# A hybrid decoder layer on eight cores: scatters, slots and row loads rearranged, and all expert weights loaded as float32 with no bf16 copies

### What is the reference?

```python
x   = layer_norm(x, ln_in_g, ln_in_b)
h   = x @ W_in + b_in                       # 1024 -> 2560
a   = a_val * sigmoid(a_gate)               # 4 x 128 columns
a   = silu(layer_norm(causal_depthwise_conv(a, 31 taps)))
s   = b_gate * causal_depthwise_conv(c_gate * v, 3 taps)
x   = LN1(ALPHA * x + concat(a, s) @ W_out + b_out)
# mixture of 16 experts in 4 groups: best group, then the two best of its 4 experts
y   = sum over the 2 chosen experts e:  w_e * (silu(x @ w_gate[e]) * (x @ w_up[e])) @ w_down[e]
r   = ALPHA * x + y
x   = LN2(r + sigmoid(r @ W_pg + b_pg) * (p @ W_pp))
```

### What does the change do?

- `COPIED` becomes empty. No bf16 copy of a weight is made in DRAM. Every expert's three loads (2 of gate and up, 1 of down) are casting loads of float32 that POOL issues: experts 0, 1, 2 together in slot (4, 0), experts 3 and 4 at the start of part m, expert n + 5 in the loop of `pool_m`, which waits for `gu(n)`. SP issues no weight load in part m.
- `weights_in` moves from the end of a POOL slot to its start.
- The scatters of tile tt - 2 are spread: `scatter(tt - 2, sl)` and `scatter_w(tt - 2, sl)` in slots 0 to 3, rather than all 12 in slot 0.
- The second half of `choose_b` becomes `choose_w` (the combine weights). In round 4 `choose_c(3)` comes ahead of it. `scatter_w` waits for its result.
- `xstat`, `rsx` and `xcast` go two slots later, the next input loads on SP from slot 5 to 7. At the start the identity's cast comes ahead of the first `xstat`.
- SP waits only for the row scatters before it loads the first row blocks, and for the weight scatters after that. The flag's store goes behind these loads.
- `pool_m` waits for `gu(1)` before it loads `pt`.

```diff
-COPIED = tuple(range(4, 16))
+COPIED = ()
...
-                    if cur and tt < 3 and 1 <= sl <= 4:
-                        xcast(tt + 1, sl - 1)
+                    if cur and tt < 3 and 3 <= sl <= 6:
+                        xcast(tt + 1, sl - 3)
...
                 done(v.tensor_tensor(b1_[:], b1_[:], c3(rk), ALU.add))
+
+            def choose_w(tt):
+
                 v.wait_ge(s["act"], at("act", ("tg", tt)))
...
-                    if cur and sl < 4 and tt < 3:
-                        xstat(tt + 1, sl)
+                    if cur and 2 <= sl <= 5 and tt < 3:
+                        xstat(tt + 1, sl - 2)
...
                     if prv and sl == 7:
                         choose_b(tt - 1)
-            choose_c(3)
+                        if tt == 4:
+                            choose_c(3)
+                        choose_w(tt - 1)
...
+                q.wait_ge(s["dve"], at("dve", ("cwv", tt)))
...
                 for sl in range(8):
+                    weights_in(q, tt, sl)
                     if prv and sl < 4:
...
-                    if cur and tt < 3 and sl < 4:
-                        rsx(tt + 1, sl)
+                    if cur and tt < 3 and 2 <= sl <= 5:
+                        rsx(tt + 1, sl - 2)
...
-                    if tt >= 2 and sl == 0:
-                        for j in range(4):
-                            scatter(tt - 2, j)
-                        for j in range(4):
-                            scatter_w(tt - 2, j)
-                    weights_in(q, tt, sl)
+                    if tt >= 2 and sl < 4:
+                        scatter(tt - 2, sl)
+                        scatter_w(tt - 2, sl)
...
-                    if tt < 2 and sl == 5:
+                    if tt < 2 and sl == 7:
...
         def weights_in(q, tt, sl):
 
-            k = (tt * 8 + sl - 8) // 2
-            if tt >= 1 and sl % 2 == 0 and k < len(COPIED):
-                n = COPIED[k]
-                q.dma_start(out=we_dram[ORD[n]], in_=w_e[ORD[n]]).then_inc(
-                    s["cp%d" % (n % 4)], up("cp%d" % (n % 4), n, 16))
-            n = {(4, 0): 0, (4, 4): 1, (4, 5): 2}.get((tt, sl))
-            if n is not None and n not in COPIED:
-                load_gu(q, n)
-                load_wd(q, n)
...
+            if (tt, sl) == (4, 0):
+                for n in range(3):
+                    if n not in COPIED:
+                        load_gu(q, n)
+                        load_wd(q, n)
...
+            q.wait_ge(s["pe"], at("pe", ("gu", 1, 3)))
             for g in range(4):
                 q.dma_start(out=pt[:, g * 4:g * 4 + 4, :],
...
             for k in range(4):
-                for a_ in "xab":
-                    sp.wait_ge(s["sc_%s%d" % (a_, k)], at("sc_%s%d" % (a_, k), 3))
+                sp.wait_ge(s["sc_x%d" % k], at("sc_x%d" % k, 3))
             sp.dma_start(out=xr[0:32, 3, :], in_=xs_dram[24 * 128:24 * 128 + 32, :]).then_inc(
                 s["ld_ovx"], up("ld_ovx", 0, 16))
             for i in range(3):
                 row(i)
+            for k in range(4):
+                sp.wait_ge(s["sc_a%d" % k], at("sc_a%d" % k, 3))
+                sp.wait_ge(s["sc_b%d" % k], at("sc_b%d" % k, 3))
```

More of the change, by code:

```diff
@@ L134, in build_nc @@
                 "st_zero ld_ovx ld_wpg ld_wpp ld_g2 st_acc ld_pt".split()
-        for stem, n in (("cp", 4), ("ld_w", 8), ("ld_xs", 4), ("ld_r", 4), ("st_x1", 4), ("rg", 2), ("sc_x", 4), ("sc_a", 4),
+        for stem, n in (("cp", 16), ("ld_w", 8), ("ld_xs", 4), ("ld_r", 4), ("st_x1", 4), ("rg", 2), ("sc_x", 4), ("sc_a", 4),
                         ("sc_b", 4), ("ld_gu", 5), ("ld_wd", 8), ("lc_gu", 5), ("lc_wd", 8), ("ld_cb", 3), ("ld_xr", 4), ("st_y", 4), ("ld_x1r", 3),
@@ L787, in choose_b @@
                                      ohg[:].unsqueeze(3).to_broadcast([128, 4, 4, 4]),
[L788 removed]
+                                     cmb[:].unsqueeze(2).to_broadcast([128, 4, 4, 4]), ALU.mult), ("cwv", tt))
             def choose_c(tt):
@@ L814, in dve_1 @@
             v.bn_aggr(mv_in[0:32, 16, :], sth[0:32, :, :]).then_inc(s["dve"], up("dve", "mvh"))
+            v.wait_ge(s["ld_pps"], at("ld_pps", 0))
+            v.tensor_copy(idb[:], idf[:]).then_inc(s["dve"], up("dve", "idb"))
             for j in range(4):
                 xstat(0, j)
-            v.wait_ge(s["ld_pps"], at("ld_pps", 0))
-            v.tensor_copy(idb[:], idf[:]).then_inc(s["dve"], up("dve", "idb"))
             v.memset(neg2[:], -1.0)
@@ L1036, in sp_1 @@
                                 s["ld_r%d" % j], up("ld_r%d" % j, tt, 16))
-            for n in range(5):
+            for n in range(3):
                 if n in COPIED:
@@ L1040, in sp_1 @@
                     load_wd(sp, n)
-            sp.wait_ge(s["dve"], at("dve", "fint"))
-            sp.dma_start(out=flags_dram[0:1, 0:1], in_=fint[0:1, 0:1]).then_inc(s["st_flag"], up("st_flag", 0, 16))
         X0, XR0, HID0, CB0, SG20, UT0, YO0, ACC0, WPG0, WPP0, GB20, PT0 = (
@@ L1260, in load_gu @@
             if n in COPIED:
-                eng.wait_ge(s["cp%d" % (n % 4)], at("cp%d" % (n % 4), n))
+                eng.wait_ge(s["cp%d" % n], at("cp%d" % n, n))
             for u in range(2):
@@ L1273, in weights_in @@
         def weights_in(q, tt, sl):
-            k = (tt * 8 + sl - 8) // 2
-            if tt >= 1 and sl % 2 == 0 and k < len(COPIED):
-                n = COPIED[k]
-                q.dma_start(out=we_dram[ORD[n]], in_=w_e[ORD[n]]).then_inc(
-                    s["cp%d" % (n % 4)], up("cp%d" % (n % 4), n, 16))
-            n = {(4, 0): 0, (4, 4): 1, (4, 5): 2}.get((tt, sl))
-            if n is not None and n not in COPIED:
-                load_gu(q, n)
-                load_wd(q, n)
+            for k in range(3 * len(COPIED)):
+                if tt * 8 + sl != 8 + k * 24 // (3 * len(COPIED)):
+                    continue
+                n, c0 = COPIED[k // 3], k % 3 * 2048
+                q.dma_start(out=we_dram[ORD[n]][:, c0:c0 + 2048].rearrange("p (a b) -> a p b", a=2),
+                            in_=w_e[ORD[n]][:, c0:c0 + 2048].rearrange("p (a b) -> a p b", a=2)).then_inc(
+                    s["cp%d" % n], up("cp%d" % n, n, 16))
+            if (tt, sl) == (4, 0):
+                for n in range(3):
+                    if n not in COPIED:
+                        load_gu(q, n)
+                        load_wd(q, n)
         def pool_m(q):
@@ L1338, in sp_m @@
             row(4)
+            for n in range(3, 5):
+                if n in COPIED:
+                    load_gu(sp, n)
+                    load_wd(sp, n)
+            sp.wait_ge(s["dve"], at("dve", "fint"))
+            sp.dma_start(out=flags_dram[0:1, 0:1], in_=fint[0:1, 0:1]).then_inc(s["st_flag"], up("st_flag", 0, 16))
             nrow = 5
```

### Where does the old version spend its time?

The page is one execution under the profiler, slowest core; times in us unless marked ns, Lnnn a source line. Parts: engine busy times, 40 slices in busy tenths (PEclk is TensorE's granted clock), DMA queues, the critical chain, the costliest instruction groups (busy, mean ns, idle before and its releaser), DMA issues.

```text
span 912.5 us, 13135 instructions; the slowest of 8 cores (889.4 to 912.5 us)
## 1 busy us (share of the span) xinstructions
PE 622.8 (68%) x3969; PEld 327.9 (36%) x3969; DVE 479.0 (52%) x952; ACT 302.9 (33%) x422; POOL 188.7 (21%) x271
## 2 busy tenths in 40 slices
PE   0527779968888498982881300589894899399890
PEld 0214443534435154451430300355441454144340
DVE  2527666855687256771676430143231233258998
ACT  1501253332515125140311300233231222369883
POOL 2205302300073000700026133000000000316423
PEclk9877989978898669986795555599986899699996
DMA  8792795799058860589505937586797972835733
GB/s 170 116 180 62 193 302 136 124 157 235 14 105 104 171 148 7 104 107 188 128 36 103 221 103 122 128 248 207 190 277 172 258 282 120 312 130 170 261 125 138
DMA packets 49681, 144.95 MB, mean 159 GB/s; under 512 B 14958, under 2 KB 17534, under 8 KB 48774
## 3 DMA queue, kind: packets, MB, share of 16 engines
q1 hardware_dynamic: 40342, 95.26, 33.6%
q0 software_dynamic: 9264, 48.78, 32.7%
HBM read 137.98 MB, written 58.96 MB: 216 GB/s over the span
## 4 chain that ended last, share of the span: by engine, by line
PE 30%; DMA 29%; DVE 17%; issue 9%; POOL 5%; ACT 4%; SPq 4%; DVEq 1%; ACTq 0%; POOLq 0%
DMA arena<-arena 11%; PE pb L1139 6%; DMA arena<-xs 6%; PE pb L1160 5%; PE pb L350 5%; DMA arena<-xslot_spill 5%; DMA arena<-cw_spill 4%; PE pb L1529 3%; PE pb L394 2%; SPq L993 2%; PE pb L373 2%; POOL cw_spill L925 2%; POOL cw_spill L921 2%; DVE arena L1620 1%; PE pb L1115 1%
## 5 line engine op out<-in xcount | busy, mean ns | idle before, releaser
L350 PE MATMUL pb<-arena 128*128 128x512 bf16 x640 | 164.6, 417 | 18.4 <-DVE arena L674 3.8
L350 PEld LDWEIGHTS pb<-arena 128*128 128x128 bf16 x640 | 65.2, 105 | 105.8 <-issue 49.9
L1139 PE MATMUL pb<-arena 128*128 128x416 bf16 x512 | 96.2, 348 | 0.0
L373 PE MATMUL pb<-arena 128*128 128x128 bf16 x576 | 50.5, 242 | 54.8 <-DMA arena<-arena 33.9
L1226 DVE TENSOR_TENSOR arena<-pb,arena 128x416 f32<-128x416 f32 x32 | 18.9, 591 | 103.2 <-DMA arena<-cw_spill 49.6
L1160 PE MATMUL pb<-arena 128*128 128x512 bf16 (+1 forms) x256 | 65.7, 413 | 6.8 <-DVE arena L1204 6.8
L1139 PEld LDWEIGHTS pb<-arena 128*128 128x128 bf16 x512 | 50.8, 100 | 44.0 <-issue 5.8
L394 PE MATMUL pb<-arena 128*128 128x512 bf16 x256 | 62.2, 386 | 4.5 <-issue 2.4
L1529 PE MATMUL pb<-arena 128*128 128x512 bf16 x256 | 61.8, 385 | 0.0
L373 PEld LDWEIGHTS pb<-arena 128*128 128x128 bf16 x576 | 38.5, 109 | 62.2 <-issue 57.7
L510 ACT ACTIVATE arena<-pb,pps 128x512 f32<-128x512 f32 x32 | 22.0, 687 | 82.9 <-PE pb L350 56.7
(11 more groups left out here) (237 smaller groups left out, 1096.8 us busy)
## 6 DMA issues: line engine op xcount, KB each, us to landing
we_spill<-w_e POOLq DMA_DIRECT2D x12, 1536.0 KB, 20.5
arena<-we_spill SPq DMA_DIRECT2D x36, 512.0 KB, 12.6
arena<-xs SPq DMA_DIRECT2D x32, 512.0 KB, 14.8
y_spill<-arena SPq DMA_DIRECT2D x24, 512.0 KB, 8.8
x_spill<-arena SPq DMA_DIRECT2D x16, 512.0 KB, 25.6
arena<-x_spill SPq DMA_DIRECT2D x16, 512.0 KB, 6.0
out<-arena SPq DMA_DIRECT2D x16, 512.0 KB, 2.9
xslot_spill<-arena SPq DMA_DIRECT2D x1, 6144.0 KB, 29.3
```

What stands on the lines that cost most here:

```text
L350: i_ = pe.matmul(b[:, :], slab[sl][:, dc, k * 128:(k + 1) * 128], xnT[:, dc, :], start=dc == 0, stop=dc == 7)
L373: pe.matmul(o, G[:, blk, j:j + 128], Tm[:, blk, j, :], start=j == 0, stop=False)
L1139: i_ = pe.matmul(banks[k][:, 0:WN], wgu[:, n % 5, u, dc, fc * 128:(fc + 1) * 128], xT[:, gi % 2, dc, cols], start=dc == 0, stop=dc == 7)
```

### How long did it take before?

| | us |
|---|---|
| median of 3 runs | 916.49 |
| lowest, highest | 911.21, 927.63 |
| the profiled execution, its own time | 914.03 |
| its span (slowest core, core 4) | 912.5 |
| spans of the 8 cores | 889.4 to 912.5 |
| median core of either die | 900.9 and 896.2, clock 0.839 and 0.838 |

### What was predicted before the run?

Small DMAs beside bf16 copies, and POOL's scatter burst, were taken to lengthen the rounds; the expert part would become DMA-bound. 912.5 - 87 (14 + 5 + 47 + 10 + 11) + 24 = 849.5, plus 1.5: 851 us, range 815 to 898.

### What happened to the run time?

Run time went down by 3.7%.

The changed kernel takes 882.25 us (median of 4 runs), the kernel before on the same chip 915.64: ratio 0.963, 95% interval [0.956, 0.970]. One of the four took 908.4 us, with a lower granted clock on cores 0 to 3 (0.81 to 0.83), and is left out of the ratio. The profiled execution took 877.0 us with a span of 875.2 (cores 854.6 to 875.2). The forecast was 851 us with a range of 815 to 898, so the time lies in the range and 31 us above the point (26 above it in the profiled execution).

A forecast was written before the change was run, and what follows sets the result against it.

The forecast's parts named there:

- The other half of the mechanism: Rounds 2 and 3: the burst of 12 scatters holds POOL for 16.2 us and the statistics stand behind it.
- Rival B: Rounds gain only PE's own waits, 34 us with round 1, rounds 0 and 4 nothing: total 893; chance 0.20.
- D: Rival: loads and stores of x, not copies, congest part 1; rounds gain about 20 from the burst, total near 885; chance 0.08.
- PE's 21 us wait: Round 0: PE waits 21.0 us for DVE; forecast to become perhaps 7, 14 us gained (5 to 22).
- the burst makes `norm` wait 7.4 us; spread, it does not: Round 4: spreading the scatters removes `norm`'s 7.4 us wait for POOL, part of 10 us gained there.
- the scatter behind nine casting loads: Round 4: tile 2's row scatters queue behind 9 casting loads, the first 8 us late, later ones on time.
- head start of 8 us: Start of expert part: row blocks start at 546.8, not 554.9, 8 us; 11 us gained there in all (3 to 18).
- The price of a cast expert: Expert part: each cast expert takes 10 us of all 16 DMA engines, against 4.0 for the bf16 load.
- The sum came to 218: Expert part: 16 + 134 + 48 + 20 = 218 us, where it takes 194: a loss of 24.
- 134 + 48 = 182: Expert part: weights, `pt`, W_pg and W_pp 13.4 x 10 = 134 us; plain traffic up to the last load 13 x 3.7 = 48.
- Rival A: Expert part: casting loads do not bind, under 6 us of DMA each; part takes 164, total 797; chance 0.12.
- Rival C: Expert part: contention raises the cast price; 20.5 us per expert gives 992 in total, 17 gives 945; chance 0.07.

The follow-up runs named there:

- e2: The kernel before with `COPIED` empty (no bf16 copies) and nothing else changed: 917.1 us, ratio 0.996.
- e5: The changed kernel with bf16 copies of experts 4 to 15 restored, one whole copy in every second slot: 859.8 us, ratio 0.937 to the kernel before.
- e6: The changed kernel with all 12 scatters of a tile back in slot 0 of the round: 903.7 us in one run.
- e7: The changed kernel with the next tile's statistics, casts and input loads back in their old slots: 895.8 us in one run.
- e8: The changed kernel with the casting loads of experts 3 and 4 held until the fifth row block has landed: 871.1 us in one run.
- e3: The changed kernel without the weight loads of experts 5 to 15, computing with weights of experts 0 to 4 instead (other output): 821.1 us.
- e4: The changed kernel with expert n + 5's load issued only once that of n + 4 has landed: 904.3 us, ratio 0.979 to the kernel before.
- e1: The changed kernel with bf16 copies of experts 4 to 15 restored, in three pieces each over rounds 1 to 3: 1008.5 us.
- c1: The changed kernel with six experts copied whole to bf16, at the ends of slots 5 and 6 of rounds 1 to 3: 868.5 us, ratio 0.948.

### Why was the prediction right in sign and 31 us too low?

**Rounds 1 to 3.** Right in size, 49.2 us gained of 52, and right in mechanism as far as the copies go. With only the copies gone (e2) rounds 2 and 3 gain 24.8 us, with copies kept and the rest reworked (e5) 22.3, with both 41.6. PE has no wait for the small DMAs left in them. The other half of the mechanism, that the burst costs time because it holds GpSimd and so the statistics, is not borne out: without copies it costs 1 us a round on cores 0 to 3, and what it costs on cores 4 to 7 are gaps in PE's own instructions (e6). Rival B, which had 34 us for these rounds and nothing in rounds 0 and 4, is out, and so is D, as e2 gains 24.8 us with the burst still there.

**Round 0.** The sum was right (14.0 of 14), its working was not. The prediction said that PE's 21 us wait would become perhaps 7. It is still 19.6:

```profile
PE pb L373 <- DMA arena<-arena: 19.6, 1, 19.6
```

As the prediction named it, the landing of the first small DMAs behind the W_in and W_out loads comes next; it comes only just before what it replaced. PE goes on with L373 at 69.0 instead of 72.8, so this wait is 4 us of the gain. The other 10 come behind it, where DVE no longer stops for the input loads; the prediction's row contained these three shorter waits (27.6 us in four pieces, the longest 19.1) and its reasoning did not use them. That the sum came to 14 was luck. e7 puts 11.7 us of the 14 to the moved statistics.

**Round 4.** 6.1 of 10. The step "the burst makes `norm` wait 7.4 us; spread, it does not" removed the wait (0.5 us is left of it), but that wait was hardly on the path: with the burst back (e6) `norm` waits 5.6 us again and the tail is 91.0 against 90.7. The other half of the step, the scatter behind nine casting loads, was right in kind: it takes 17.4 us to land. What the 6 us are was not taken apart; `choose_w` behind `choose_c` is the edit left, and was not tried alone.

**Start of the expert part.** 1.1 of 11, the largest miss ahead of the experts. The prediction took the head start of 8 us as a gain and gave the last row load about its old 18.4 us. The step that failed is the first of these. The load that ends the chain stands behind the wait for the weight scatters, as it did before. Counted from the first scatter of tile 3 it starts after 23.4 us (at 490.9), where it had started after 25.6, so 2 of the 8 us reached it. Then it took 21.7 us, 3 more than before. e8 shows that these are the two cast experts: with them held back it is 6.5 us and the start 33.4 us.

**The expert part.** The mechanism was right: bound by DMA, engines full, and by the casting loads (e3). The price of a cast expert was right, 10.4 us against 10 (e3; 9.3 to 10.9 on the eight cores). The sum came to 218 and measured 225.8 (219.4 in the mean of the eight cores). The term mis-sized is the DMA time from the issue of load 5, at 529.8 us, to the last load's landing: 134 + 48 = 182 forecast, 192 measured (the last load's issue at 661.0 and 61.1 us to landing). At 10.4 the weights are 13.4 x 10.4 = 139 of it, and 53 are left for the plain traffic, which was priced at 3.7 us an iteration by the best window that the trace had the earlier trace rows. One step was wrong in form: PE was expected to wait for weights of gate and up. It waits for combine weights, row blocks and free result buffers; e4 turns one into the other and gains nothing. Rival A (expert part at 164) is what e3 measures when the loads are gone, 165.7, and so is out for the loads themselves. Rival C (17 us and more per expert) is out at 10.4, though some single loads took 61 us to land: that is a queue, not a price.

**Who issues the loads.** The Trainium skill (DMA: Bandwidth & Descriptors, Issuing engines are not separate DMA queues) says that the DMAs of all issuers run on the same 16 DMA engines and interleave, and that issuing from several engines saves issue time only. The trace agrees that the two issuers share the engines: a row block that SP issued took 47.7 us to land behind GpSimd's casting loads. The 33 us that the expert part is longer are another matter, as the loads changed from bf16 to float32 along with their issuer.

### What carries over to other kernels?

A transfer's price is its time of full engines, taken from a window with a share near 1 or by leaving the transfers out; its time to landing is a queue's length and may be several times that. Two halves of a change with opposite signs should be split before it is kept: here one of them alone gave 0.937, both 0.963. The time that a wait costs can differ between cores that run the same program (the burst, 1 us on four cores and 8 to 9 on the others), so an experiment read on its slowest core alone can name the wrong share. Work that is cheap where the engines idle (a copy in slots 5 and 6) and dear where they are full belongs in the idle place, but not within the few us in which a small transfer on the critical path is under way.

### What did the runs show that was not expected?

- A copy in DRAM whose access pattern is rearranged into half rows, `p (a b) -> a p b`, made 82,800 packets for the kernel's 49 MB on that queue instead of the 9,264 of whole copies (e5), and GpSimd stood at the issue of the 36 such DMAs for 241 us (e1).
- With the casting loads out of the expert part the granted clock there was 0.99 and PE's idle time 8 us of 166, against 0.90 and 56 us of 227 in the changed kernel.
- A burst of 12 scatters on GpSimd goes with gaps of up to 1.9 us between PE's instructions, 2.9 to 6.3 us a round, on cores 4 to 7, and with none to speak of on cores 0 to 3 (e6).
- Copies in slots 5 and 6 cost the rounds nothing at all (c1: 86.5, 93.4, 91.6 against 86.5, 93.3, 91.6), but the tail behind them was 6 us longer.
